# One plain pair instead of two at the head of each feed-forward part, its units each making a whole pair of token sums; gate tiles in two homes

## The edit

The modes become one plain pair and ten pairs with the gate in group form, and the plain head has four units instead of eight. Each of these four units, gate and up, now makes one set of token sums. The gate tiles of a pair lie by turns in tmp and in xb and the upper half of snapT, the copy of P1 moves to snapT's first quarter, the up result goes straight to its own tiles, and VectorE's and ScalarE's leftover steps are taken at other events (VectorE no longer splits weight tiles at P1). TensorE's program is the same text and follows HEAD and MODES.

```diff
--- before.py
+++ after.py
...
 CHUNKS = ((0, 6), (6, 11))
-MODES = ("PP", "PP") + ("SP",) * 9
-HEAD = 2
+MODES = ("PP",) + ("SP",) * 10
+HEAD = 1
 DOWN_PAIRS = (1, 0, 2, 3, 1, 0, 2, 3)
...
             return 4 * up + {"P1": 0, "P2": 1, "P6": 2, "P5": 3, "P3": 0, "P7": 1, "P4": 2}[which]
+        def sums_at(n, up):
+            return 2 * n + up if HEAD == 1 else None if up else n
+        def gate_buf(n):
+            if n < 2 * HEAD or n // 2 % 2 == 0:
+                return tmp[:, n % 2, :]
+            return snapT[:, 2:4, :].rearrange("p a b -> p (a b)") if n % 2 else xb[:]
...
                     act.wait_ge(gate_read, base + n + 1)
-                    act.activation(tmp[:, n % 2, :], tmp[:, n % 2, :], ACT.Silu).then_inc(gate_ready, 1)
+                    act.activation(gate_buf(n), gate_buf(n), ACT.Silu).then_inc(gate_ready, 1)
...
-                    if not up:
+                    j = sums_at(n, up)
+                    if j is not None:
                         act.wait_ge(x_ready, KD * (s + 1))
-                        if KP * f + n:
-                            act.wait_ge(t_dve, 5 * (KP * f + n))
-                        act.activation(xb[:], xT[:, 2 * n, :], ACT.Copy, scale=h_scale(s, 2 * n)).then_inc(t_act, 1)
+                        if KP * f + j:
+                            act.wait_ge(t_dve, 5 * (KP * f + j))
+                        act.activation(xb[:], xT[:, 2 * j, :], ACT.Copy, scale=h_scale(s, 2 * j)).then_inc(t_act, 1)
                     ahead(done - 1)
-                    if not up:
-                        act.wait_ge(t_dve, 5 * (KP * f + n) + 4)
-                        act.activation(ht_h[:, :, n, :], snapT[:], ACT.Copy).then_inc(t_act, 1)
-                        silu(n)
-                    else:
-                        high(n)
+                    if j is not None:
+                        act.wait_ge(t_dve, 5 * (KP * f + j) + 4)
+                        act.activation(ht_h[:, :, j, :], snapT[:], ACT.Copy).then_inc(t_act, 1)
+                    (high if up else silu)(n)
...
                             act.wait_ge(block_sum, BLOCK_SUMS * (q - 1) + P1_SUMS)
-                        act.activation(snapT[:, 2, :], PS[:, bank_of("P1", up), 0:HALF], ACT.Copy).then_inc(p1_copied, 1)
+                        act.activation(snapT[:, 0, :], PS[:, bank_of("P1", up), 0:HALF], ACT.Copy).then_inc(p1_copied, 1)
                         ahead(done, own - 1)
...
                         ahead(done, own)
-                    elif which == "P6" and late:
-                        half_of(*late.pop())
                     elif which == "P5":
                         ahead(done, own + 1)
+                        while late:
+                            half_of(*late.pop(0))
                     elif which == "P3":
...
                     elif which == "P4":
-                        half_of(2 * t, up)
-                        late.append((2 * t + 1, up))
+                        late.extend([(2 * t, up), (2 * t + 1, up)])
...
                     elif event[0] == "unit":
-                        if late:
-                            half_of(*late.pop())
+                        while late:
+                            half_of(*late.pop(0))
                         if event[1] % 2 == 0:
...
                         _, c, m, p = event
-                        if late:
-                            half_of(*late.pop())
+                        while late:
+                            half_of(*late.pop(0))
                         if p == 0:
...
                         dve.wait_ge(act_lo, base + n - 1)
-                    dve.tensor_tensor(two(tmp[:, 2 + n % 2, :]), two(tmp[:, n % 2, :]), up_of, ALU.mult)\
+                    dve.tensor_tensor(two(tmp[:, 2 + n % 2, :]), two(gate_buf(n)), up_of, ALU.mult)\
                        .then_inc(prod_ready, 1)
...
-                    if not up:
-                        token_sums(n)
+                    j = sums_at(n, up)
+                    if j is not None:
+                        token_sums(j)
                     ahead(done - 1)
...
                             dve.wait_ge(prod_ready, base + n - 1)
-                        take(two(tmp[:, n % 2, :]), pair(2 * (n % 2))).then_inc(gate_read, 1)
-                        dve.wait_ge(t_act, X_TURNED + 2 * (KP * f + n) + 2)
-                        dve.tensor_tensor(ht_l[:, :, n, :], snapT[:], ht_h[:, :, n, :].bitcast(F32), ALU.subtract)\
-                           .then_inc(t_dve, 1)
+                        take(two(gate_buf(n)), pair(2 * (n % 2))).then_inc(gate_read, 1)
+                        token_low(j)
                     else:
                         product(n, pair(2 * (n % 2) + 1))
+                        token_low(j)
                         low(n)
...
                             zero_sum(s + 1)
+                def token_low(j):
+                    if j is not None:
+                        dve.wait_ge(t_act, X_TURNED + 2 * (KP * f + j) + 2)
+                        dve.tensor_tensor(ht_l[:, :, j, :], snapT[:], ht_h[:, :, j, :].bitcast(F32), ALU.subtract)\
+                           .then_inc(t_dve, 1)
...
                     else:
-                        dve.tensor_tensor(tmp[:, n % 2, :], tmp[:, n % 2, :], rstd[:], ALU.mult).then_inc(gate_read, 1)
+                        dve.tensor_tensor(gate_buf(n), gate_buf(n), rstd[:], ALU.mult).then_inc(gate_read, 1)
...
-                def group_step(g, which, t, up, done, late):
+                def finish(late, late_low):
+                    while late:
+                        t, up, q = late.pop(0)
+                        for n in (2 * t, 2 * t + 1):
+                            half_of(n, up, q)
+                            if up:
+                                late_low.append(n)
+                def group_step(g, which, t, up, done, late, late_low):
                     q = GROUPS * f + g
-                    own = BY_FIRST[f, g, "a"].n + (6 if MODES[t][1] == "P" else 4)
+                    alone = MODES[t][1] == "P"
+                    own = BY_FIRST[f, g, "a"].n + (6 if alone else 4)
                     first = 4 * up
-                    u3, p1 = snapT[:, 1:2, :], snapT[:, 2:3, :]
-                    tile0, tile1 = two(tmp[:, 2 * up, :]), two(tmp[:, 2 * up + 1, :])
-                    c12 = tmp[:, 2 * up, HALF:TOK]
-                    if which == "P1":
-                        ahead(done, own - 1)
-                    elif which == "P6":
+                    u3, p1 = snapT[:, 1:2, :], snapT[:, 0:1, :]
+                    part0, part1 = (tmp[:, 2 + a, :] if up else gate_buf(2 * t + a) for a in range(2))
+                    c12 = part0[:, HALF:TOK]
+                    def place_free(a):
+                        if up:
+                            dve.wait_ge(act_lo, base + 2 * t + a - 1)
+                        elif t >= HEAD + 2:
+                            dve.wait_ge(prod_ready, base + 2 * t + a - 3)
+                        else:
+                            dve.wait_ge(prod_ready, base + 2 * HEAD - 1 + a)
+                    if which == "P6":
                         reach(done)
                         dve.wait_ge(p1_copied, q + 1)
-                        if base + 2 * t >= 2:
-                            dve.wait_ge(act_lo if up else prod_ready, base + 2 * t - 1)
-                        add(q, P1_SUMS, tile0, PS[:, first + 1:first + 3, 0:HALF], p1.to_broadcast([P, 2, HALF]))
+                        place_free(0)
+                        add(q, P1_SUMS, two(part0), PS[:, first + 1:first + 3, 0:HALF], p1.to_broadcast([P, 2, HALF]))
+                        finish(late, late_low)
                         ahead(done, own)
-                        if late:
-                            low(late.pop())
                     elif which == "P5":
...
                         ahead(done, own + 3)
+                        while late_low:
+                            low(late_low.pop(0))
                     elif which == "P4":
...
                         add(q, C12_SUM, c12, PS[:, bank_of("P3", up), 0:HALF], c12, V_SUM)
-                        dve.wait_ge(act_lo if up else prod_ready, base + 2 * t)
-                        add(q, C2_SUMS, tile1, PS[:, first + 2:first + 4, 0:HALF], u3.to_broadcast([P, 2, HALF]))
-                        half_of(2 * t, up, q)
-                        half_of(2 * t + 1, up, q)
-                        if up:
-                            low(2 * t)
-                            late.append(2 * t + 1)
-                late, at = [], 0
+                        place_free(1)
+                        add(q, C2_SUMS, two(part1), PS[:, first + 2:first + 4, 0:HALF], u3.to_broadcast([P, 2, HALF]))
+                        late.append((t, up, q))
+                        if alone:
+                            finish(late, late_low)
+                late, late_low, at = [], [], 0
                 for n_event, event in enumerate(EVENTS):
...
                         n = event[1]
```

(11 more changed lines are left out.)

## What the kernel has to compute

```python
D_MODEL, D_FF = 1024, 2816

def half_ffn(x, g, w_gate, w_up, w_down):
    h = rmsnorm(x, g)
    return 0.5 * ((jax.nn.silu(h @ w_gate) * (h @ w_up)) @ w_down)

for layer in range(DEPTH):
    xp = xp + half_ffn(xp, ln_ffn[layer, 0], ffn_w_gate[layer, 0], ffn_w_up[layer, 0], ffn_w_down[layer, 0])
    xs = xs + half_ffn(xs, ln_ffn[layer, 0], ffn_w_gate[layer, 0], ffn_w_up[layer, 0], ffn_w_down[layer, 0])
    ...
    xp = xp + mp
    xs = xs + ms
    xp = xp + half_ffn(xp, ln_ffn[layer, 1], ffn_w_gate[layer, 1], ffn_w_up[layer, 1], ffn_w_down[layer, 1])
    xs = xs + half_ffn(xs, ln_ffn[layer, 1], ffn_w_gate[layer, 1], ffn_w_up[layer, 1], ffn_w_down[layer, 1])
```

## Where the time went without the edit

| | before |
|---|---|
| time, median of 3 runs | 2175.68 us (2175.67 to 2177.58) |
| profiled execution, own time | 2179.37 us |
| its span | 2177.7 us |
| TensorE matmul busy | 2121.8 us (97%), 17908 instructions |
| VectorE busy | 1344.2 us (62%) |
| ScalarE busy | 865.3 us (40%) |
| chain that ended last | PE 91%, DVE 5%, ACT 2% |
| mean granted TensorE clock | 0.99 |

### One profiled run, no edit

The page is one execution under the profiler, slowest core; times in us unless marked ns, Lnnn a source line. Parts: engine busy times, 40 slices in busy tenths (PEclk is TensorE's granted clock), DMA queues, the critical chain, the costliest instruction groups (busy, mean ns, idle before and its releaser), DMA issues.

```text
span 2177.7 us, 41989 instructions
## 1 busy us (share of the span) xinstructions
PE 2121.8 (97%) x17908; PEld 2062.7 (95%) x17908; DVE 1344.2 (62%) x2052; ACT 865.3 (40%) x1232; POOL 67.2 (3%) x140
## 2 busy tenths in 40 slices
PE   7999999999988999999999999999999999999998
PEld 7999999998977899999999999999997599999997
DVE  6763675686456557636656754765668547645754
ACT  5431343444244444313335432333457635322333
POOL 0000000100100000000000000000102300000000
PEclk9999999999999999999999999999999999999999
DMA  4332232533200333322323333332324423332321
GB/s 136 103 107 88 80 108 68 133 82 87 75 11 2 83 91 114 107 83 83 105 71 116 98 88 93 112 95 73 110 69 137 137 78 107 93 98 83 117 74 64
DMA packets 318361, 199.15 MB, mean 91 GB/s; under 512 B 10006, under 2 KB 313266, under 8 KB 318168
## 3 DMA queue, kind: packets, MB, share of 16 engines
q1 hardware_dynamic: 309840, 174.49, 27.2%
q0 software_dynamic: 6160, 19.84, 3.1%
q10 hardware_dynamic: 2176, 2.15, 0.3%
HBM read 188.52 MB, written 8.05 MB: 90 GB/s over the span
## 4 chain that ended last, share of the span: by engine, by line
PE 91%; DVE 5%; ACT 2%; issue 1%; DMA 0%; ACTq 0%; DVEq 0%
PE PS L2505 65%; PE PS L2526 17%; PE PS L2676 4%; PE PS L3218 1%; PE PS L3137 1%; DVE wlo L1609 1%; PE PS L3151 0%; PE PS L3120 0%; DVE X L2052 0%; PE PS L3203 0%; PE PS L3140 0%; PE PS L3021 0%; ACT whi L959 0%; PE PS L2516 0%; PE PS L2744 0%
## 5 line engine op out<-in xcount | busy, mean ns | idle before, releaser
L2505 PE MATMUL PS<-hb_h,whi 128*128 128x260 f32 x2448 | 497.5, 284 | 1.8 <-DVE hb_l L2430 1.8
L2505 PE MATMUL PS<-hb_h,wlo 128*128 128x260 f32 x2448 | 494.9, 284 | 0.0
L2505 PE MATMUL PS<-hb_l,whi 128*128 128x260 f32 x2448 | 492.8, 283 | 0.0
L2505 PEld LDWEIGHTS PS<-hb_h,whi 128*128 128x128 f32 x2448 | 379.8, 189 | 4.5 <-DVE wlo L1609 1.4
L2505 PEld LDWEIGHTS PS<-hb_h,wlo 128*128 128x128 f32 x2448 | 377.6, 189 | 0.0
L2505 PEld LDWEIGHTS PS<-hb_l,whi 128*128 128x128 f32 x2448 | 376.5, 188 | 0.0
L1609 DVE TENSOR_TENSOR wlo<-stage,whi 128x1024 fp32r<-128x1024 f32 (+1 forms) x193 | 232.3, 1204 | 116.9 <-ACT whi L959 111.3
L1609 DVE TENSOR_TENSOR wlo<-stage_x,whi 128x1024 fp32r<-128x1024 f32 (+1 forms) x148 | 175.5, 1188 | 90.5 <-ACT whi L959 90.3
L959 ACT ACTIVATE whi<-stage 128x1024 fp32r<-128x1024 f32 (+1 forms) x193 | 199.9, 1037 | 68.3 <-PE PS L2505 42.2
L959 ACT ACTIVATE whi<-stage_x 128x1024 fp32r<-128x1024 f32 (+1 forms) x148 | 151.2, 1024 | 175.5 <-DVE stage_x L1601 109.7
L1813 DVE SCALAR_TENSOR_TENSOR tmp<-PS,rstd 128x520 f32<-128x520 f32 x64 | 44.6, 698 | 235.9 <-PE PS L2505 235.9
(11 more groups left out here) (472 smaller groups left out, 3740.0 us busy)
## 6 DMA issues: line engine op xcount, KB each, us to landing
stage<-in_ffn_w_up SPq DMA_DIRECT2D x88, 512.0 KB, 3.9
stage_x<-in_ffn_w_gate SPq DMA_DIRECT2D x36, 1024.0 KB, 5.1
stage<-in_w_in_e SPq DMA_DIRECT2D x28, 512.0 KB, 3.8
stage_x<-in_ffn_w_down SPq DMA_DIRECT2D x20, 512.0 KB, 4.2
stage<-in_ffn_w_down SPq DMA_DIRECT2D x40, 256.0 KB, 2.7
stage<-in_w_in_o SPq DMA_DIRECT2D x20, 512.0 KB, 3.8
stage<-in_ffn_w_gate SPq DMA_DIRECT2D x16, 512.0 KB, 3.9
stage_x<-in_ffn_w_down SPq DMA_DIRECT2D x20, 384.0 KB, 3.6
```

Source lines behind the costliest of these rows:

```text
L2505: mm = pe.matmul(psum[:, half, :], w, x(k, half), start=first and w is hi and x is rhs_hi, stop=last and w is lo)
```

## Measured

Slower: a run takes 2.4% more time than it did.

| | before | after |
|---|---|---|
| time, median | 2176.63 us (2175.67 to 2177.62) | 2230.41 us (2228.95 to 2233.70) |
| ratio after to before | | 1.0245 (95% interval 1.0232 to 1.0257) |
| profiled span | 2177.7 us | 2227.4 us |
| TensorE matmul busy | 2121.8 us | 2122.4 us |
| mean granted clock | 0.99 | 0.978 |

A forecast was written before the change was run, and what follows sets the result against it. The prediction took TensorE to bound the feed-forward parts, with new waits for token sums: 3 x 12.3 + 14.7 (first part) + 4.8 (clock) - 5.8 (fewer matmuls) = 50.6 us more, hence 2226 us, between 2208 and 2238.

The forecast's parts named there:

- The main cause: First block product (P1) of each feed-forward part waits for four pairs of token sums: 12.3 us, in the first part 17.6.
- The gain, 5.8 us: TensorE, plain head: one pair fewer removes 12 matmuls per part, 1.44 us, 5.8 us in four parts.
- When TensorE gets there: Last part's head: four plain units of 5.76 us instead of eight, the fourth ending at 1814.85.
- When VectorE gets there: VectorE's token sums after the norm at 1802.39: four turns and extras take 25 us, so P1 starts at about 1827.2.
- three hops through ScalarE's copy: Each later VectorE turn first waits for ScalarE's scaled copy, 0.75 us each, 2.3 in all.
- the 17.6 us of the first part: TensorE's wait in the first part, 2.94 us before, becomes 17.6, so 14.7 more.
- One reason was wrong: Head of the last part: VectorE cannot start its sums before the norm is out, at 1802.39.
- The clock, the term that was too small: Matmuls at the 1.2 GHz level behind three new TensorE waits cost 1.6 us each, 4.8 in all.
- What was said to be harmless: Buffer moves in the groups touch only VectorE and ScalarE, which have slack there; no time was added for them.
- The other side: Not slower if VectorE's turns fitted into the four units: 2170 us, held unlikely; faster 4%, within 0.2% 2%.

## Afterwards

### Why the prediction was right

**The main cause.** TensorE's first block product of each feed-forward part waits for four sets of token sums, and with a plain head of four units instead of eight VectorE cannot finish them in time. The waits are 17.36, 12.11, 11.60 and 12.12 us, 53.2 in all, where the kernel before had one of 2.94 us. With only the head put back to two pairs the kernel took 2178.56 us, a ratio of 1.0001 (0.9991 to 1.0011) to the kernel before; with the sums left out in parts two to four it took 2186.81 us, so those three waits and the slow matmuls behind them are about 43.6 of the 53.8 us lost.

**The gain, 5.8 us.** The prediction took 12 matmuls of 0.12 us off each part. The instruction count fell by 48, and with the sums left out parts two to four were 1.5, 1.3 and 1.5 us shorter than before. The gain is real and about the size forecast; it is a ninth of the added waiting.

**When TensorE gets there.** The prediction put four units at 5.76 us each and so the end of the head 23 us earlier. TensorE came to the wait at 1863.15 - 12.12 = 1851.03 us in the last part, 18.3 us behind the norm's matmul at 1832.7. In the kernel before the eight units ended at 1837.89, 41.2 us behind its norm at 1796.7; 23 less is 18.2.

**When VectorE gets there.** It had been forecast from four turns of 4.65 us, three hops through ScalarE's copy of 0.75, 3.5 more for the first group's weight tiles and their sums, and 0.6 for an activation's low part: 25 us. The trace has 24.7: turns of 4.65 us, gaps of 0.86, 0.25 and 0.85 us, and a second turn that carries the group's tiles (1845.61 to 1850.24, 4.6 us). The terms of the forecast give a wait of 12.5 us (1802.4 + 25 against 1814.85), and not the 12.3 that it wrote down; the waits were 12.11, 11.60 and 12.12, and the 17.6 us of the first part was 17.36. The hops account for most of the difference: 2.0 us in place of 2.3. The same work, in half the units, had half the time in which it could hide.

**One reason was wrong, though it moved no number.** The prediction said that VectorE cannot start before the norm is out. The first sum did start at the forecast distance from the norm, and VectorE was idle for 8.40 us until then. But what it waited for, ScalarE's scaled copy, reads xT and not rstd; it comes behind the norm only by the order of ScalarE's program. rstd was out at 1836.35 (1835.71 + 0.64) and VectorE took the first result at 1841.23, behind the first sums and a weight tile. With these made ahead of the norm, the chain would end up to 4.9 us earlier per part; that is an estimate from these rows, and no run tried it.

**The clock, the term that was too small.** The prediction gave 4.8 us for three new waits and nothing more for the longer first one, since after the 2.94 us wait the matmuls had been 0.22 us apart for 3.5 us. Behind the waits of the changed kernel the half pace lasted 5.8, 3.3, 5.6 and 6.0 us, together 20.7 us, of which 1 - 0.12/0.217 = 0.45 is lost: 9.3 us. The kernel before had lost 1.6 of that kind, so the change cost 7.7. With TensorE kept busy through the waits by matmuls of no use to the result, the granted clock stayed at 1.00, the first block product began as long after the norm as before (30.4 us in the last part), and the four parts were 9.0 us shorter together; the median fell by 7.6 us to 2222.84, and runs of one kernel lie up to 5 us apart. In the changed kernel's trace the granted clock was still 1.00 at the start of the last wait, 0.50 from 1856 on, and 0.50 until 1869.16, that is the lower of the two levels, 1.2 GHz. By the Trainium skill, page "TensorE: Matmul & The Clock Gate", Part 1, TensorE's clock is 1.2 GHz once it has been idle, and with how many slow matmuls the same kernel begins differs from run to run. The trace agrees on the level; and it shows such a difference between waits of one execution, with 3.3 us at half pace behind a wait of 12.11 us and 6.0 behind one of 12.12. Why the one was shorter no run here shows.

**The sum.** Waits 53.2 - 2.9 = 50.3, clock 7.7, matmuls -5.8: 52.2 us. In the profiled executions the four parts, from norm to norm, grew by 13.8, 12.3, 13.0 and 13.6 us, 52.7 in all. The medians differ by 53.8 us and the profiled spans by 49.7: the profiled execution of before was 2.7 us above its median and that of the changed kernel 1.4 below. In the spans the change has 1.6 us less before the first norm (31.4 against 33.0) and 1.6 less between the third part's end and the last part (263.3 against 264.9), in stretches that it does not touch. The forecast of 2226 us was 4.4 us under the measured 2230.4. The clock is 2.9 of them, and the waits, forecast at 51.6, take 1.3 off. The other 2.8 are less than runs of one kernel differ by.

**What was said to be harmless.** That the moved homes and steps would touch only engines with slack holds: with them alone the time is that of before within about 0.1%.

**The other side.** Had VectorE's turns fitted in, the kernel would have taken about 2170 us. With the sums left out in parts two to four, the groups there ran without any new wait and gave back 4.3 us, so the arithmetic of the change was sound; what it lacked was time for the sums. Some of the loss can be had back: with the wait moved behind the two products that do not read the sums, the kernel took 2220.84 us, 9.6 less, and still 2.03% (1.81 to 2.24) more than before.

### What to carry to other kernels

Before cutting the work that hides a preparation, add up the preparation as a chain, from its first input to its last output, with the hops between engines, and set it against the time that is left; here 24.7 us stood against 12.6 (from the first sum at 1838.42 to the end of the head at 1851.03). The share of busy time says nothing of it: VectorE is busy 61% of the span, and no other wait of TensorE's grew by more than 0.1 us. Look also at why the chain starts when it does: here by the order of one engine's program. A long wait of TensorE's here also cost the slow matmuls behind it, 9.3 us on top of 53.2, so price it with a range from several waits, not from one; and put a wait before the first instruction that reads the data, not at the head of the group.

### What the runs showed of the hardware

Two waits of the same length (12.11 and 12.12 us) were followed by 3.3 and 6.0 us at a granted clock of 0.50. With 94 to 140 matmuls of no use to the result in the place of the four waits, the granted clock stayed at 1.00.
